# Two lent gather buffers early in the expert loop, and a second fetch of half the query weights

**Trace summary.** How to read it: one execution, slowest core, us unless ns; L and a number is a source line. 1 busy time by engine, 2 the same in 40 slices (tenths; PEclk the granted TensorE clock), 3 DMA queues, 4 the chain that set the end, 5 groups by cost and what they waited for, 6 DMA issues and landing times.

```text
span 972.0 us, 13808 instructions
## 1 busy us (share of the span) xinstructions
PE 742.5 (76%) x4618; PEld 385.7 (40%) x4618; DVE 590.8 (61%) x1472; ACT 384.1 (40%) x1175; POOL 299.7 (31%) x317
## 2 busy tenths in 40 slices
PE   6999989989999777765875765866755856766664
PEld 4777767577666423421422311411411411211121
DVE  2132453573647987498577767777766766755454
ACT  2140532232245454456634334335334334333344
POOL 3100010203332633263344433333433343333330
PEclk9999999999999776695766755755855865555555
DMA  9922229618998999999999999999999999999994
GB/s 340 306 100 87 87 90 297 251 41 312 404 416 314 385 425 426 407 386 426 426 426 427 426 426 427 426 427 423 426 427 425 426 427 427 425 427 427 425 427 187
DMA packets 66635, 345.35 MB, mean 355 GB/s; under 512 B 8915, under 2 KB 14134, under 8 KB 29686
## 3 DMA queue, kind: packets, MB, share of 16 engines
q0 software_dynamic: 42352, 306.16, 75.9%
q1 hardware_dynamic: 24080, 38.24, 11.8%
q10 hardware_dynamic: 134, 0.08, 0.0%
HBM read 341.93 MB, written 3.54 MB: 355 GB/s over the span
## 4 chain that ended last, share of the span: by engine, by line
DMA 42%; PE 34%; DVE 9%; issue 8%; ACT 6%; ACTq 0%; DVEq 0%; POOL 0%; POOLq 0%
DMA uv<-in_peer_uv,idx 41%; PE ps L682 10%; PE ps L1108 6%; DVE uv L2012 3%; PE ps L1031 3%; PE ps L1085 2%; PE ps L1121 2%; PE ps L792 2%; PE ps L674 1%; ACT acts L1428 1%; ACT wz L1431 1%; PE ps L773 1%; ACT h L1466 1%; ACT acts L1420 1%; ACT L1420 1%
## 5 line engine op out<-in xcount | busy, mean ns | idle before, releaser
L2012 DVE CUSTOM_DVE_ANT_0 uv<-ps,uv 128x1024 f32<-128x1024 f32 x288 | 350.2, 1222 | 198.2 <-DMA uv<-in_peer_uv,idx 166.0
L643 POOL DMA_INDIRECT uv<-in_peer_uv,idx x288 | 277.1, 962 | 466.9 <-PE ps L1108 403.1
L1108 PE MATMUL ps<-uv,wz 128*32 128x256 f32 x2304 | 266.5, 550 | 196.6 <-ACT wz L1431 196.1
L1420 ACT ACTIVATE acts<-dots 128x1 f32<-128x1 f32 x288 | 58.2, 202 | 371.4 <-DVE dots L2012 371.2
L1108 PEld LDWEIGHTS ps<-uv,wz 128*32 128x32 f32 x2304 | 54.2, 130 | 376.4 <-ACT wz L1431 352.2
L682 PE MATMUL ps<-hT,ring 128*128 128x256 f32 (+2 forms) x512 | 123.0, 399 | 0.0
L682 PEld LDWEIGHTS ps<-hT,ring 128*128 128x128 f32 x512 | 96.1, 190 | 22.6 <-issue 1.0
L1431 ACT ACTIVATE wz<-cst,acts 128x32 f32<-128x32 f32 x288 | 92.5, 321 | 9.4
L1428 ACT ACTIVATE acts<-acts,wT 128x1 f32<-128x1 f32 x288 | 84.8, 295 | 9.3
L1085 PE MATMUL ps<-hla,e 128*128 128x512 f32 x160 | 81.4, 601 | 9.0 <-DVE dots L2012 7.9
L1085 PE MATMUL ps<-hlb,e 128*128 128x512 f32 x128 | 73.0, 668 | 0.0
(11 more groups left out here) (338 smaller groups left out, 721.4 us busy)
## 6 DMA issues: line engine op xcount, KB each, us to landing
ring<-in_w_in SPq DMA_DIRECT2D x8, 2048.0 KB, 8.6
uv<-in_peer_uv,idx POOLq DMA_INDIRECT x288, 19.9
tslot<-in_w_out SPq DMA_DIRECT2D x2, 2048.0 KB, 20.8
tslot<-in_w_branch_a SPq DMA_DIRECT2D x2, 1024.0 KB, 10.6
tslot<-in_w_branch_b SPq DMA_DIRECT2D x1, 2048.0 KB, 17.4
ring<-in_w_out SPq DMA_DIRECT2D x1, 2048.0 KB, 9.1
tslot<-in_w_peer_q SPq DMA_DIRECT2D x1, 2048.0 KB, 8.4
ring<-in_w_peer_q SPq DMA_DIRECT2D x1, 2048.0 KB, 10.3
```

The costliest lines, as they stand in the source:

```text
L643: pool.indirect_dma_start(uv[s][:, :], None, peer_uv, bass.IndirectOffsetOnAxis(ap=idx[:, u, at:at + 1], axis=0)).then_inc(uv_landed[s], 16)
L1108: ins = pe.matmul(ps[32 * c:32 * c + 32, bank, c0:c0 + 256], wz[q % NS], uv[s][:, D + 256 * c:D + 256 * c + 256], start=opens, stop=True, ...
L1420: act.activation(acts[:, 0, s:s + 1], dots[:, s:s + 1], ACT.Gelu).then_inc(gelu_done, 1)
L2012: dve.tensor_tensor_reduce(u, rows, u, 1.0, 0.0, ALU.mult, ALU.add, dots[:, s:s + 1]).then_inc(dotted, 1)
```

**Timings so far.**

- time, median of 3 runs: 972.03 us (971.8 to 975.09)
- the profiled execution: 974.26 us, its span 972.0 us
- PE / DVE / ACT / POOL busy: 742.5 / 590.8 / 384.1 / 299.7 us
- DMA moved: 345.35 MB, mean 355 GB/s
- of it by the gathers' queue: 306.16 MB
- chain that ended last: DMA 42%, PE 34%, DVE 9%, issue 8%

**Computes.**

```python
q = (hb @ w_q).reshape(PEER_BLOCK, PEER_HEADS, 2, PEER_HALF)
s = jnp.einsum('thcd,hcnd->thcn', q, sub_keys)
sv, si = lax.top_k(s, PEER_TOPK)
cand = (sv[:, :, 0, :, None] + sv[:, :, 1, None, :]).reshape(PEER_BLOCK, PEER_HEADS, kk)
...
fv, fpos = lax.top_k(cand, PEER_TOPK)
eidx = jnp.take_along_axis(cidx, fpos, axis=-1)
wts = jax.nn.softmax(fv, axis=-1)
act = jax.nn.gelu(jnp.einsum('thkd,td->thk', u[eidx], hb), approximate=False)
return jnp.einsum('thk,thkd->td', (wts * act), v[eidx])
```

**Modification.** The slot of `wq1` (ring slot 0, 16 KB in each partition) is lent to two more buffers, 10 and 11, which enter the rotation at gather 4 and leave it after gather 23. The last gather in them is number 19. When gather 19 has been combined, `wq1` is fetched again into the slot, as the unit `wq1b`, and the prompt tiles' queries read that. The rotation is now a queue: a list of buffers with points at which some enter at its head and some leave. Buffers 5 and 6 enter at gather 29, after the second output piece (wB1), and 4 and 7 at gather 34, after wB3, where before 4 to 7 entered together at gather 31. The gain row `gffn` is issued ahead of the wait for the lent slot. The norm of tile B and its two transposes move by two gathers.

```diff
-         ("wo1", 5, "o2"), ("wq0", 6, "o1"), ("wq1", 0, "woC"), ("wo0b", 3, "za7")]
+         ("wo1", 5, "o2"), ("wq0", 6, "o1"), ("wq1", 0, "woC"), ("wo0b", 3, "za7"), ("wq1b", 0, "lent")]
...
-NB = 10
-EARLY, WIDER = 16, 31
+NB = 12
+OPENS = {0: (0, 1, 2, 3), 4: (10, 11), 16: (8, 9), 29: (5, 6), 34: (4, 7)}
+CLOSES = {24: (10, 11)}
+
+
+def buffer_order():
+
+    queue, order = [], []
+    for q in range(NQ):
+        queue = list(OPENS.get(q, ())) + [s for s in queue if s not in CLOSES.get(q, ())]
+        order.append(queue[0])
+        queue = queue[1:] + queue[:1]
+    return order
...
 def slot_of(q):
 
-    if q < EARLY:
-        return q % 4
-    return (8, 9, 0, 1, 2, 3)[(q - EARLY) % 6] if q < WIDER else (4, 5, 6, 7, 1, 2, 3, 8, 9, 0)[(q - WIDER) % NB]
+    return ORDER_OF_BUFFERS[q]
...
+LENT = max(q for q in range(NQ) if slot_of(q) > 9)
...
-NORM_AT, HIGH_AT, LOW_AT = (27, 56), (28, 66), (30, 74)
+NORM_AT, HIGH_AT, LOW_AT = (27, 58), (28, 66), (30, 74)
...
-WORK += [("hB0", "a", 57, 57, 5), ("hB1", "a", 58, 58, 4), ...
+WORK += [("hB0", "a", 59, 59, 5), ("hB1", "a", 60, 60, 4), ...
...
+        (uv10, uv11), _ = place(ring_at, ("uv10", [P, 2 * D]), ("uv11", [P, 2 * D]))
...
+                if last == "lent":
+                    sp.wait_ge(mixer_out, 16 * N_MIX_OUT)
+                    sp.dma_start(gffn[:, :], g_ffn[0:1, :].broadcast_to([P, D])).then_inc(gffn_landed, 16)
+
+                    sp.wait_ge(combined, LENT + 1)
...
-            sp.wait_ge(mixer_out, 16 * N_MIX_OUT)
-            sp.dma_start(gffn[:, :], g_ffn[0:1, :].broadcast_to([P, D])).then_inc(gffn_landed, 16)
...
-                if q == EARLY:
+                if q == 4:
+
+                    pool.wait_ge(filled, AT["pqC"] + 1)
+                if q == 16:
 
                     pool.wait_ge(work_filled, WORK_AT["zb7"] + 1)
-                if q == EARLY + 1:
+                if q == 17:
 
                     pool.wait_ge(merged, KT)
-                if q == WIDER:
+                if q == 29:
+
+                    pool.wait_ge(work_filled, WORK_AT["wB1"] + 1)
+                if q == 34:
 
                     pool.wait_ge(work_filled, WORK_AT["wB3"] + 1)
...
-                unit, w = f"wq{h0 // 4}", slot(f"wq{h0 // 4}", KT)
+                unit = ("wq0", "wq1b")[h0 // 4]
+                w = slot(unit, KT)
```

More of the change, by code:

```diff
@@ L157 @@
 SUM_AT = {C: ((4, 0),) * 4, A: ((6, 0), (6, 256), (7, 0), (7, 256)), B: ((4, 0), (4, 256), (5, 0), (6, 0))}
-NB = 10
-EARLY, WIDER = 16, 31
+NB = 12
[8 more added lines that the diff above has]
+    return order
+ORDER_OF_BUFFERS = buffer_order()
 def slot_of(q):
-    if q < EARLY:
-        return q % 4
-    return (8, 9, 0, 1, 2, 3)[(q - EARLY) % 6] if q < WIDER else (4, 5, 6, 7, 1, 2, 3, 8, 9, 0)[(q - WIDER) % NB]
+    return ORDER_OF_BUFFERS[q]
+LENT = max(q for q in range(NQ) if slot_of(q) > 9)
 USES = [sum(slot_of(p) == slot_of(q) for p in range(q + 1)) for q in range(NQ)]
@@ L240 @@
     WORK += [(f"wB{_i}", "b", SECOND_PIECES[_i][1], _drain, _b)]
-WORK += [("hB0", "a", 57, 57, 5), ("hB1", "a", 58, 58, 4), ("pq2", "a", 33, 34, 5), ("ps2", "a", 35, 36, 5),
+WORK += [("hB0", "a", 59, 59, 5), ("hB1", "a", 60, 60, 4), ("pq2", "a", 33, 34, 5), ("ps2", "a", 35, 36, 5),
          ("fq0", "a", 36, 37, 4)]
@@ L379, in hybrid_step @@
         hl = (hla, hlb)
-        uv = (uv0, uv1, uv2, uv3, uv4, uv5, uv6, uv7, uv8, uv9)
+        (uv10, uv11), _ = place(ring_at, ("uv10", [P, 2 * D]), ("uv11", [P, 2 * D]))
+        uv = (uv0, uv1, uv2, uv3, uv4, uv5, uv6, uv7, uv8, uv9, uv10, uv11)
         xq = (h2[:, 0, :].rearrange("p (q e) -> p q e", q=4), h2[:, 1, :].rearrange("p (q e) -> p q e", q=4),
@@ L513, in _ @@
             for unit, i, last in UNITS:
-                if last in WORK_AT:
+                if last == "lent":
+                    sp.wait_ge(mixer_out, 16 * N_MIX_OUT)
+                    sp.dma_start(gffn[:, :], g_ffn[0:1, :].broadcast_to([P, D])).then_inc(gffn_landed, 16)
+                    sp.wait_ge(combined, LENT + 1)
+                elif last in WORK_AT:
                     sp.wait_ge(work_filled, WORK_AT[last] + 1)
```

**Effect.** The kernel now needs 0.57% less time.

| | before | after |
|---|---|---|
| time, median | 973.0 us (971.8 to 975.44, 16 runs) | 967.48 us (966.9 to 971.47, 16 runs) |
| span of the profiled execution | 972.0 us | 965.9 us |
| DMA moved | 345.35 MB | 347.44 MB |

The ratio is 0.9943, 95% interval 0.9933 to 0.9952: 0.57% faster, 5.5 us.

A forecast was written before the change was run, and what follows sets the result against it. The prediction took the DMA engines to bind the kernel from about 325 us on, so only their earlier idle time counted: 972.0 - 5.0 (idle removed) + 5.8 (second fetch) = 972.8 us, range 968.0 to 977.5.

The forecast's parts named there:

- a dip around 305 us: From 295 to 325 us, where gathers wait for buffers: 5.4 us idle, nearly all taken as filled.
- 5 us of idle time removed: From 295 to 325 us, gathers started sooner fill nearly all of the DMA engines' idle time: about 5 us removed.
- only lengthen the queue: From 245 to 265 us, DMA share 1.00 and 1.02: the two lent buffers gain nothing in those 20 us.
- The price, 5.8 us for 2.1 MB: Query weights fetched again in the dip's stretch, scaled from 2.6 MB costing 7.2 us: 5.8 us added.
- the low rate of 380 GB/s: Behind the output weights issued at 243.96 us: 0.4 MB less moved over 20 us, 1.0 us charged to the loads.
- The strongest slower case: Dip stays, last buffers waiting for the output product and the refetch holding up gathers: only the price left, about 978 us.
- The starting point: Time of the kernel before, from which the sum started: 972.0 us.
- From 325 us on the kernel is DMA-bound: From about 325 us on the DMA engines bind; from 400 to 960 us always busy, share 1.01, 422 GB/s.
- waits which vanish before 295 us: TensorE and VectorE waits that vanish before 295 us are given back to full DMA engines; no gain counted.

**Why the prediction was wrong.**

**The main cause.** The kernel took 967.48 us instead of 973.0, 5.5 us less. The two lent buffers keep the DMA engines at full rate from the start of the gathers on, and two more buffers opened at gather 29 instead of 31 keep them there through the dip at 285 to 320 us, where the kernel before moved only 318 GB/s. With everything but the earlier opening (lent buffers, second fetch and moved norm in place, buffers 4 to 7 opened together at gather 31) the kernel took 970.36 us against 973.86 for the kernel before, ratio 0.9961. The kernel before with nothing but the second fetch added (ratio 0.9997) and with nothing but the norm moved (0.9993) show no effect that can be measured, so that 0.4% falls to the lent buffers by difference; no run has them alone. The kernel before with only the earlier opening gave 0.9973, and everything together 0.9943. In the trace of the full change, 11.0 us of unused DMA capacity between 229 and 437 us are gone, 4.9 us of them are spent on the second fetch, and 6.1 us are the gain in span of the two profiled executions.

**What held.** The prediction said that the gathers' bytes bind the kernel in the long run, that the change pays only through what the DMA engines leave unused ahead of that, and that a dip around 305 us, where gathers wait for buffers, has room. From 437 to 950 us both kernels move 426 GB/s, and the dip of 318 GB/s over 285 to 320 us rose to 423.

**The term that failed: 5 us of idle time removed.** The sum was 5.0 us removed and 5.8 us added; the removed term measured 11.0 us (by rates against 426 GB/s, 16.0 us lay unused between 229 and 437 us before and 5.0 after). It was read from the busy share of the DMA engines: against 1.01, shares of 0.91, 0.73 and 0.85 leave 5.4 us in 295 to 325 us. The rates of the same rows, 344, 255 and 327 GB/s against 426, leave 3.5 MB or 8.3 us. Over 285 to 320 us the change won 3.7 MB, 8.6 us. The busy share showed only part of the missing rate. The Trainium skill, page "Perfetto Trace Analysis", section "Identifying the Most-Contended Engine", says to judge DMA by the utilization of the memory bandwidth instead of occupancy, since 16 DMA engines make occupancy misleading. The trace agrees: 5.4 us by share, 8.3 us by rate.

**The same mistake hid the first part of the gain.** The prediction took 245 to 265 us as full because the share was 1.00 and 1.02, and let the lent buffers "only lengthen the queue" there. From 229 to 255 us the kernel before moved 374 GB/s at a share of 0.99; the kernel after, with the same load of the output weights in the same place, moved 421 at 1.01. That is 1.2 MB, 2.9 us, found where nothing was expected. Four buffers of 1 MB did not fill the engines, and six nearly did: in the four kernels with lent buffers the stretch moved 411 to 421 GB/s, and in the four without them 364 to 374.

**The price, 5.8 us for 2.1 MB.** At the 426 GB/s of the other stretches the fetch is worth 4.9 us. The 0.9 us above that came from the low rate of 380 GB/s behind the load of output weights at 244 us, put down to that load; it was the want of buffers, since the kernel after carries the same load at 422 GB/s. And what the fetch costs depends on what else fills the dip: the kernel before with the fetch added took 973.65 us against 974.4, and the full change without the fetch 967.33 us, not measurably faster than with it. The strongest slower case of the prediction had the dip stay and the full price of 5.8 us on top. With the buffers opened as before and the fetch added, the fetch itself went into the dip (379 instead of 318 GB/s) and cost nothing that can be measured.

**The starting point.** The sum began at 972.0 us, the median of three runs; sixteen gave 973.0. That lessened the miss by luck: the time was 5.3 us off, but the forecast change of +0.8 us was 6.3 us away from the measured -5.5.

**"From 325 us on the kernel is DMA-bound" was too early.** VectorE waits for no gather from dot product 24 (about 305 us) to 400 us, before or after, and the dot products have the same lead over the kernel before, 3.7 us, at number 24, 56 and 59. The prediction said that waits which vanish before 295 us would be given back to full DMA engines. VectorE's waits for gathers from 219 to 300 us fell by 17.5 us; 13.6 us of that came back as waits for TensorE and ScalarE, and 3.7 us were kept as lead. Where the lead outran the supply, the prediction was right: with the last buffers opened late it shrank from 11.7 us at dot product 62 to 5.1 at 74, with waits for gathers. The price of the engines' pace is a hole at 389 to 437 us (396 GB/s before, 388 after), which stood on the page before as two slices of 407 and 386 GB/s and was passed over. It took back 0.9 us of what was won earlier: with all ten buffers in use, a gather cannot start until a sum over an earlier one is done, and GpSimd waited 21 us for such sums there.

**What to carry to other kernels.**

Where DMA bounds the end, make the account in bytes: missing rate times length, stretch by stretch from the first transfer to the last, and not in busy share. Look at the stretches whose share already reads 1.0 too; a low rate there can mean too few transfers in flight. An added fetch costs only what the holes cannot hold (2.1 MB in a dip of 3.8 MB here). A filled hole pays in full only if the consumers are far enough on to free the buffers that the next gathers need; otherwise part of it can come back as a later hole.

**What the runs showed of the hardware that was not expected.**

With too few buffers behind the indirect gathers the DMA rate falls while the busy share hardly shows it: with four buffers of 1 MB the stretch from 229 to 255 us moved 364 to 374 GB/s at shares of 0.98 to 0.99, with six 411 to 421 GB/s at 1.00 to 1.01, the other loads being the same. From 437 to 950 us all eight kernels moved 425 or 426 GB/s. The Trainium skill, page "HBM Reference", section "Specifications (TRN2)", gives about 425 GB/s for a core that streams alone, bounded by its 16 DMA engines; the traces agree with the figure.

TensorE's clock at one place differs between executions of nearly the same kernel: the sixteen query matmuls at 381 to 383 us took 3.79 us in the full change, at the lower of the two levels (1.2 GHz, granted 0.50), and 2.05 us at the higher in the same kernel with the norm of tile B two gathers earlier (2.4 GHz, 1.00), and dot product 56 behind them came at 387.2 and at 383.8 us. With the DMA engines bounding the end, little of these 3.4 us is left there: the spans of the two executions are 965.9 and 965.2 us.
